# Neighbourhood attention over a 16 by 64 grid: query blocks of 8 grid columns by 16 rows in place of 2 rows by 64 columns

### Which function is being tuned?

```python
row_start = clip(r - 4, 0, 16 - 8)             # 8 rows of keys for a query in row r
col_idx = clip(c - 8, 0, 64 - 16) + arange(16) # 16 columns of keys for a query in column c
s_loc = q . k_window * scale + rpb[d_row + 7, d_col + 15]    # 8 * 16 keys
s_ctx = q . k_context * scale                                # 256 keys
p = softmax(concat(s_loc, s_ctx))
o = p_loc . v_window + p_ctx . v_context
y = o * silu(g)
```

### What was edited?

A query block is now a strip of 8 grid columns by all 16 rows. The keys it needs lie in its own strip and its two neighbours, so a middle block reads 3 tiles of 128 grid keys and an edge block 2, with 2 tiles of context. The logits lie in 640 columns. For this, q, k and v of the grid are written column by column (a strip is contiguous), and the outputs are written back to row order. The bias table is padded to 31 by 31 in DRAM, skewed into rows, and loaded for each of the 8 columns of a strip by one DMA per head, spread over the blocks of the segment before; VectorE reorders it while it adds the mask, and once more for the edge blocks, which come after the six middle blocks. The preparation of the table is taken apart into three steps between weight loads of the first block's stage.

The diff, cut:

```diff
-    first = np.clip(q - 8, 0, 48)
-    inside = (q[None] >= first[:, None]) & (q[None] < first[:, None] + 16)
-    return np.tile(np.where(inside, np.float32(0), np.float32(NEG)), (2, 1)).astype(np.float32)
+    r = np.arange(16)
+    first = np.clip(r - 4, 0, 8)
+    rows = (r[None] >= first[:, None]) & (r[None] < first[:, None] + 8)
+    d = np.arange(24)[None] - 8 - np.arange(8)[:, None]
+    cols = (d >= -8) & (d < 8)
+    both = cols[:, None, :, None] & rows[None, :, None, :]
+    inside = np.concatenate([both.reshape(P, 384), np.tile(rows, (8, 1))], 1)
+    return np.where(inside, np.float32(0), np.float32(NEG)).astype(np.float32)
...
-        N_LOG = 896
-        BT = [[region(25600, 14, 64), region(26496, 14, 64)], [region(21376, 14, 64), region(0, 14, 64)]]
+        N_LOC = 384
+        N_LOG = N_LOC + CTX
+        BT = [[region(25616, 2, N_LOC), region(26384, 2, N_LOC)], [region(21376, 2, N_LOC), region(0, 2, N_LOC)]]
-        NMASK = region(25232, 64)
-        PAD = region(28944, 6, P)
-        rpb_pad = dram("rpb_pad", (2, 6, 15, P))
-        rpb_skew = dram("rpb_skew", (2, 6, 64, 15, 64))
+        NMASK = region(27792, N_LOC + 16)
+        PAD = region(28944, 6, 31)
+        rpb_pad = dram("rpb_pad", (2, 6, 31, 31))
+        rpb_skew = dram("rpb_skew", (2, 6, 16, 16, 31))
-        ROWS = S // 64
-        ORDER2 = (0, 1, 6, 7, 2, 3, 4, 5, 8, 9)
-        EDGES, GRID_BLOCKS = 4, 8
+        ORDER2 = (1, 2, 3, 4, 5, 6, 0, 7, 8, 9)
+        GRID_BLOCKS, FIRST_EDGE = 8, 6
...
-            return row_start(2 * b), row_start(2 * b + 1) + 8 - row_start(2 * b)
+            first = max(b - 1, 0)
+            return first, min(b + 2, GRID_BLOCKS) - first
         def tiles_of(n):
             first, count = window_of(n)
-            return [(first // 2 + i, i) for i in range((count + 1) // 2)] + [(8, 5), (9, 6)]
+            return [(first + i, i) for i in range(count)] + [(8, 3), (9, 4)]
+        def bias_of(bt, n):
+            first, count = window_of(n)
+            at = P if first == 0 and count == 2 else 0
+            return bt[:, 0, at:at + P * count]
+        def by_column(v):
+            return v.rearrange("p (a k) -> p k a", k=24)
+        def strips(v):
+            return v[:, 0:S].rearrange("p (c r) -> p r c", r=16)
+        def grid_block(v, b):
+            return v[:, 0:S].rearrange("p (r c) -> p c r", c=64)[:, 8 * b:8 * b + 8, :]
...
-            for h in range(6):
-                sp.dma_start(PAD[0:15, h, 48:79], io["na_rpb_2"][l, h]).then_inc(n_bias, 16)
-            sp.wait_ge(n_bias, 16 * 6 * (l + 1))
-            sp.dma_start(rpb_pad[l].rearrange("h a k -> a h k"), PAD[0:15]).then_inc(n_padded, 16)
+            sp.dma_start(PAD[8:23, :, 0:31], io["na_rpb_2"][l].rearrange("h a k -> a h k")).then_inc(n_bias, 16)
+        def put_padded(sp, l):
+            sp.wait_ge(n_bias, 16 * (l + 1))
+            sp.dma_start(rpb_pad[l].rearrange("h a k -> a h k"), PAD[0:31]).then_inc(n_padded, 16)
+        def skew_rows(sp, l):
             sp.wait_ge(n_padded, 16 * (7 * l + 1))
             for h in range(6):
                 src = rpb_pad[l, h]
-                sp.dma_start(rpb_skew[l, h].rearrange("q a c -> a q c"),
-                             bass.AP(tensor=src.tensor, offset=src.offset + 63, ap=[[P, 15], [-1, 64], [1, 64]])
+                sp.dma_start(rpb_skew[l, h].rearrange("r (b a) k -> b r (a k)", b=2),
+                             bass.AP(tensor=src.tensor, offset=src.offset + 15 * 31, ap=[[8 * 31, 2], [-31, 16], [1, 8 * 31]])
                              ).then_inc(n_padded, 16)
...
-                    pieces = [(3, 64, S, CTX)]
-                    if count > 8:
-                        pieces = [(3, 0, 64 * first + 512, 64)] + pieces
+                    pieces = [(3, S, CTX)]
                     if count > 0:
-                        pieces = [(2, 0, 64 * first, 512)] + pieces
-                    for bank, to, c0, c in pieces:
+                        pieces = [(2, P * first, P * count)] + pieces
+                    for bank, c0, c in pieces:
                         for h in range(2):
-                            ins = nc.tensor.matmul(psum[:, bank + 2 * h, to:to + c], tq[HALF[h], queries(n)],
+                            ins = nc.tensor.matmul(psum[:, bank + 2 * h, 0:c], tq[HALF[h], queries(n)],
                                                    tk[HALF[h], c0:c0 + c], start=True, stop=True)
...
+                if q < 3:
+                    dst = (tk, tq, tv)[q][:, c0:c0 + c]
+                    if j >= 3 and c0 < S:
+                        dst = strips((tk, tq, tv)[q])[:, c0 // 64:(c0 + c) // 64, :]
+                        src = src.rearrange("p (r c) -> p r c", c=64)
+                    C.activation(dst, src, ACT.Copy, scale=SCALE if (j < 3 and q == 0) or (j >= 3 and q == 1) else 1.0
+                                 ).then_inc(g_evac[n % 2], 1)
...
-                    load_bias(0)
                 for n in range(chunks(l)):
+                    if hp == 2 and n < 8:
+                        load_bias(0, n)
...
-            def load_bias(hp):
+            def load_bias(hp, c):
                 for h in range(2):
-                    src = rpb_skew[l, 2 * hp + h]
-                    for half in range(2):
-                        act.dma_start(BT[hp % 2][h][HALF[half]], src[:, 1 - half:15 - half, :]).then_inc(n_bt[hp % 2], 16)
+                    act.dma_start(BT[hp % 2][h][16 * c:16 * c + 16, 1, :].rearrange("p (a k) -> p a k", k=24),
+                                  rpb_skew[l, 2 * hp + h, :, :, 7 - c:31 - c]).then_inc(n_bt[hp % 2], 16)
...
+                    if hp < 2 and n < 8:
+                        load_bias(hp + 1, n)
...
-                        at = first - 2 * ORDER2[n] + 6
-                        V.tensor_tensor_reduce(log[:, 0:64 * count], flat(2 + 2 * h, 2)[:, 0:64 * count],
-                                               bt[h][:, at:at + count, :].rearrange("p a c -> p (a c)"),
+                        V.tensor_tensor_reduce(log[:, 0:P * count], psum[:, 2 + 2 * h, 0:P * count], bias_of(bt[h], n),
                                                1.0, -3e38, ALU.add, ALU.max, accum_out=st[:, 2:3]).then_inc(u_logits, 1)
-                    V.tensor_reduce(st[:, 3:4], psum[:, 3 + 2 * h, 64:64 + CTX], AX.X, ALU.max).then_inc(u_logits, 1)
+                    V.tensor_reduce(st[:, 3:4], psum[:, 3 + 2 * h, 0:CTX], AX.X, ALU.max).then_inc(u_logits, 1)
...
-                    V.tensor_tensor(Y2[:, hp + 5, queries(n)], psum[:, 3, 384:512], ng[:, queries(n)], ALU.mult).then_inc(u_evac, 1)
+                    y, o, g_ = Y2[:, hp + 5, queries(n)], psum[:, 3, 384:512], ng[:, queries(n)]
+                    if n < GRID_BLOCKS:
+                        b = ORDER2[n]
+                        y, o, g_ = grid_block(Y2[:, hp + 5], b), o.rearrange("p (c r) -> p c r", r=16), grid_block(ng, b)
+                    V.tensor_tensor(y, o, g_, ALU.mult).then_inc(u_evac, 1)
...
-                def mask_middle():
-
+                def mask_edges():
+                    rows = NMASK[:, N_LOC:].rearrange("p (o r) -> p o r", o=1).to_broadcast([P, 24, 16])
                     for h in range(2):
-                        own(V.memset(bt[h][HALF[0], 10, :], NEG))
-                        own(V.memset(bt[h][HALF[1], 2, :], NEG))
+                        own(V.tensor_tensor(bt[h][:, 0].rearrange("p (c r) -> p c r", r=16), by_column(bt[h][:, 1]), rows, ALU.add))
                 dve.wait_ge(v_turned, VT_DONE + 6 * l + 2 * hp + 1)
                 V.tensor_copy(VR2[:, 0:8].rearrange("p a c -> p (a c)"), flat(2, 2)).then_inc(v_rows[1], 1)
                 dve.wait_ge(n_mask, 16 * (l + 1))
-                dve.wait_ge(n_bt[hp % 2], 16 * 4 * ((l + 1) if hp == 1 else 2 * l + hp // 2 + 1))
+                dve.wait_ge(n_bt[hp % 2], 16 * 16 * ((l + 1) if hp == 1 else 2 * l + hp // 2 + 1))
                 for h in range(2):
-                    own(V.tensor_tensor(bt[h], bt[h], NMASK.rearrange("p (o c) -> p o c", o=1).to_broadcast([P, 14, 64]), ALU.add))
+                    own(V.tensor_tensor(bt[h][:, 0].rearrange("p (k a) -> p k a", k=24), by_column(bt[h][:, 1]),
+                                        NMASK[:, 0:N_LOC].rearrange("p (k a) -> p k a", k=24), ALU.add))
...
+                    if hp1 == HP - 2 and j in (1, 5):
+                        pad_rows(sp, (j - 1) // 4)
                     if hp1 == HP - 2 and j in (2, 6):
-                        pad_rows(sp, (j - 2) // 4)
+                        put_padded(sp, (j - 2) // 4)
+                    if hp1 == HP - 2 and j in (4, 8):
+                        skew_rows(sp, (j - 4) // 4)
```

More of the change, by code:

```diff
@@ L103, in window_mask @@
 def window_mask():
-    q = np.arange(64)
-    first = np.clip(q - 8, 0, 48)
-    inside = (q[None] >= first[:, None]) & (q[None] < first[:, None] + 16)
-    return np.tile(np.where(inside, np.float32(0), np.float32(NEG)), (2, 1)).astype(np.float32)
+    r = np.arange(16)
[6 more added lines that the diff above has]
```

(54 more changed lines are left out.)

### What does the profiler show before the change?

The page is one execution under the profiler, slowest core; times in us unless marked ns, Lnnn a source line. Parts: engine busy times, 40 slices in busy tenths (PEclk is TensorE's granted clock), DMA queues, the critical chain, the costliest instruction groups (busy, mean ns, idle before and its releaser), DMA issues.

```text
span 3202.0 us, 49455 instructions
## 1 busy us (share of the span) xinstructions
PE 3132.2 (98%) x19859; PEld 2540.0 (79%) x19859; DVE 1426.4 (45%) x3303; ACT 1243.3 (39%) x2582; POOL 806.2 (25%) x407
## 2 busy tenths in 40 slices
PE   8999999999999998999999999999999999999999
PEld 6877877788887877778887888877888788877787
DVE  3342122221213126489323456545546835554566
ACT  4443444443443434421412433254333423355342
POOL 2155555111111123223244211100223111111231
PEclk9999999999999999999999999999999999999999
DMA  6123313244523234222534311111004231111113
GB/s 195 45 56 85 86 53 90 61 118 144 132 93 88 88 113 130 90 86 86 195 134 152 91 40 47 39 32 32 27 27 128 101 74 46 45 39 32 34 41 145
DMA packets 314858, 267.32 MB, mean 83 GB/s; under 512 B 64133, under 2 KB 277209, under 8 KB 314634
## 3 DMA queue, kind: packets, MB, share of 16 engines
q1 hardware_dynamic: 198970, 133.71, 14.5%
q10 hardware_dynamic: 115664, 130.49, 13.4%
HBM read 220.87 MB, written 48.58 MB: 84 GB/s over the span
## 4 chain that ended last, share of the span: by engine, by line
PE 51%; DVE 4%; ACT 3%; issue 1%; DMA 1%; ACTq 1%; POOL 0%; DVEq 0%; SPq 0%; POOLq 0%
PE psum L1509 25%; PE psum L383 7%; PE psum L308 5%; PE psum L1643 2%; PE psum L1623 2%; PE psum L1632 2%; PE psum L3135 1%; PE psum L1546 1%; DVE act_lo L2536 1%; PE psum L1536 1%; PE psum L3126 1%; PE psum L1552 0%; PE psum L3110 0%; DVE arena L449 0%; PE psum L1579 0%
## 5 line engine op out<-in xcount | busy, mean ns | idle before, releaser
L2716 POOL TENSOR_TENSOR w_lo<-w_raw,w_hi 128x1024 fp32r<-128x1024 f32 x122 | 298.9, 2450 | 1464.0 <-ACT w_hi L3216 750.1
L1509 PE MATMUL psum<-act_hi,w_hi 128*128 128x512 f32 (+1 forms) x1376 | 512.4, 372 | 7.0 <-DVE act_lo L456 3.6
L2886 PE MATMUL psum<-act_hi,w_hi 128*128 128x512 f32 x1280 | 504.9, 394 | 6.8 <-ACT arena L1207 5.7
L2886 PE MATMUL psum<-act_lo,w_hi 128*128 128x512 f32 x1280 | 507.0, 396 | 0.0
L2886 PE MATMUL psum<-act_hi,w_lo 128*128 128x512 f32 x1280 | 503.8, 394 | 0.0
L1509 PE MATMUL psum<-act_lo,w_hi 128*128 128x512 f32 (+1 forms) x1376 | 503.7, 366 | 0.0
L1509 PE MATMUL psum<-act_hi,w_lo 128*128 128x512 f32 (+1 forms) x1376 | 503.4, 366 | 0.0
L1509 PEld LDWEIGHTS psum<-act_hi,w_hi 128*128 128x128 f32 x1376 | 259.9, 189 | 60.2 <-issue 15.0
L3693 DVE CUSTOM_DVE_ANT_0 arena<-psum,arena 128x256 f32<-128x256 f32 (+2 forms) x384 | 103.6, 325 | 456.2 <-PE psum L2935 180.0
L1509 PEld LDWEIGHTS psum<-act_hi,w_lo 128*128 128x128 f32 x1376 | 259.8, 189 | 45.2 <-issue 5.1
L1509 PEld LDWEIGHTS psum<-act_lo,w_hi 128*128 128x128 f32 x1376 | 260.1, 189 | 42.6 <-issue 5.5
(11 more groups left out here) (407 smaller groups left out, 5360.5 us busy)
## 6 DMA issues: line engine op xcount, KB each, us to landing
w_raw<-in_attn_w_in SPq DMA_DIRECT2D x80, 512.0 KB, 3.8
w_raw<-in_w_in SPq DMA_DIRECT2D x64, 512.0 KB, 3.9
spare<-in_w_mod ACTq DMA_DIRECT2D x24, 1024.0 KB, 8.2
x<-arena ACTq DMA_DIRECT2D x24, 512.0 KB, 2.9
arena<-weight_rows ACTq DMA_DIRECT2D x16, 512.0 KB, 6.6
w_raw<-in_ssm_w_in SPq DMA_DIRECT2D x16, 512.0 KB, 3.7
arena<-mc_mat ACTq DMA_DIRECT2D x16, 512.0 KB, 3.6
arena<-x ACTq DMA_DIRECT2D x16, 512.0 KB, 5.4
```

What stands on the lines that cost most here:

```text
L1509: ins = nc.tensor.matmul(psum[:, n % 2, 0:c], w[:, slot % 2, k * P:(k + 1) * P], a[:, k, c0:c0 + c], start=(m == 0), stop=(m == 23))
L2716: G.tensor_tensor(w_lo[:, par], w_raw[:, par], w_hi[:, par].bitcast(F32), ALU.subtract).then_inc(slot_split, 1)
L2886: ins = nc.tensor.matmul(psum[:, h % 2, :], w[:, (3 + j) % 2, k * P:(k + 1) * P], a[:, k, c:c + 512], start=(m == 0), stop=(m == 23))
```

### How fast was the old version?

| quantity | before |
|---|---|
| median of 3 runs | 3204.37 us |
| the profiled execution's own time | 3204.22 us |
| span of the profiled execution | 3202.0 us |
| TensorE matmul busy | 3132.2 us (98%) |
| VectorE busy | 1426.4 us (45%) |
| ScalarE busy | 1243.3 us (39%) |
| GpSimd busy | 806.2 us (25%) |
| granted TensorE clock, mean | 0.996 |

### What was predicted before the run?

TensorE was taken to bound the neighbourhood segments. Transposes 22.9, products 21.4 and scores 22.8 us sum to 67 us; with 3 us given back for short waits, the forecast was 3140 us, range 3128 to 3162.

### What happened to the run time?

New time over old: 0.9879, so faster.

The kernel after takes 3165.3 us (median of 4 runs, 3164.52 to 3168.68), the kernel before 3204.7 us (4 runs): the ratio is 0.9879, 95% interval 0.9867 to 0.9891. The change gains 39 us; 64 were forecast.

What follows compares the result with a forecast made beforehand.

Steps and rivals of the forecast that it cites:

- The main cause of the gain: Neighbourhood segments: TensorE is the bound, so each instruction removed there shortens the kernel by nearly its own busy time.
- The instruction counts: Six segments: 168 fewer tiles; grid scores go from 96 pieces of 512 and 48 of 64 to 72 of 384 and 24 of 256.
- The price of a tile: TensorE in the segments: group busy time over 648, 0.136 us per transpose and 0.128 us per product, for 168 tiles.
- 0.136 us per transpose: TensorE's transposes in the segments: 88.3 us over 648, so 168 fewer tiles save 22.9 us.
- 0.128 per product: TensorE's products with the values in the segments: 82.7 us over 648 matmuls, so 21.4 us go.
- the scores: TensorE's grid scores: 54.2 and 8.0 us now, 39.4 us afterwards by prices per piece, a gain of 22.8 us.
- one strided addition more per head: VectorE in the segments: added work said to be beside TensorE, with no separate price.
- 3 us for all short waits: Whole kernel: 3 us given back from the 67 us gain for new short waits.
- The way to no gain: About 60 blocks: 96 issues and strided writes delay ScalarE, TensorE waits over 1.1 us each; 70 us, 3207 us; chance 0.02 same, 0.03 slower.

### Why was the prediction right in direction and too large in size?

The forecast was 3140 us (3128 to 3162), faster by 64 us; measured were 3165.3 us, faster by 39. The main cause of the gain is as said: TensorE bounds the six neighbourhood segments (one per pair of heads and layer), and the eight blocks of strips read 38 tiles of keys per head and segment, 22 of them grid keys, where the blocks of two full rows read 52, 36 of them grid keys. The instruction counts came out exactly. The segments took 663.3 us before and 619.3 after, and with VectorE's rewrite of the bias for the edge blocks left out 608.3, 55.0 us less than before. What was missed lies in three steps.

**The price of a tile was an average, and what is saved is a margin: 12 of the 25 us missed.** The prediction divided a group's busy time by its count: 0.136 us per transpose, 0.128 per product, and the scores in the same way, shape by shape, 67 us in all. The busy time of a run of instructions holds the end of its last one, over which TensorE already starts the next group. A run of 6 transposes in the kernel before is recorded with 0.82 us, but the projection behind it starts after 0.57:

```profile
2102.13 0.82 PE L1632 MATMUL psum<-ident,arena 128*128 128x128 f32 x6
2102.70 0.47 PE L1509 MATMUL psum<-act_hi,w_hi 128*128 128x512 f32 x1
```

A run of 5 in the changed kernel with the edge rewrite left out:

```profile
2099.91 0.71 PE L1655 MATMUL psum<-ident,arena 128*128 128x128 f32 x5
2100.37 0.47 PE L1534 MATMUL psum<-act_hi,w_hi 128*128 128x512 f32 x1
```

0.82 against 0.71 and 0.57 against 0.46: one tile less is worth 0.11 us. Counted from the start of each instruction to the start of the next, in layer 0's first segment, transposes fell from 13.6 to 10.5 us, products from 13.7 to 10.7 and scores from 14.1 to 11.1, 9.2 us where the prediction had 11.2. Over all six segments transposes fell by 18.5 us (22.9 forecast), products by 18.3 (21.4) and scores by 18.2 (22.8): 55.0 us, just what the segments lost. The scores were the most oversized term, as their shapes also overlap each other: summed by shape they are busy 96.5 us before, together 84.5. With each grid block's first tile turned and multiplied twice more the changed kernel took 40 us more, not the 51 us of the averages; by busy time a further transpose cost 0.107 us and a further product 0.111. The Trainium skill (TensorE: Matmul & The Clock Gate, Step-by-step: what each phase is for) says that the drain of one matmul overlaps the fill of the next, so that a single one costs more than each of a stream; by that rule a removed member of a run saves only its streaming time, and the two traces agree, with 0.11 us saved against the average of 0.136.

**VectorE's added work was called a matter beside TensorE: 11.0 us.** The prediction listed "one strided addition more per head" and gave back 3 us for all short waits. It looked at VectorE's share of busy time, about half, and not at the place: the addition stands directly in front of logits that TensorE soon needs. It cost waits of 0.9, 0.9 and 1.6 us in three segments and, in a fourth, 3.6 us of waits and 6.8 us at half clock (a granted clock of 0.5, 1.2 GHz in place of 2.4). With it left out, the segments are 11.0 us shorter; with it made one block earlier, 7.2 us. The fourth was so dear because GpSimd began to split weights just as VectorE was late: VectorE's 128x1 addition took 1.46 us. Over the whole trace it took 0.15 to 0.16 us in 84 places and 0.29 to 2.08 in the 12 where GpSimd was splitting. That alone cost nothing: with the rewrite left out the same addition took 1.27 us beside GpSimd and TensorE did not wait. So the second of the two waits, 2.1 us, needed both; the first, 1.5 us, is like the 1.6 us of the segment before, where GpSimd was idle at that moment. The Trainium skill (GPSIMD Engine Reference, 1. Specifications) says that GpSimd shares its SBUF interfaces with VectorE and that they contend where VectorE's instruction has two SBUF inputs or uses both ports; the addition has two such inputs, and its slowing agrees.

**A step far from the attention was not priced at all: 6.1 us.** The prediction did not mention that the preparation of the bias table is now taken apart between weight loads. Its skew transfers now run just ahead of the merge weights that the first block reads back from DRAM on the other queue. VectorE starts the merge at 845.3 us in place of 840.6, evacuates late, and TensorE waits 4.5 us, with 3.4 us of half clock behind it. With the preparation put back in one place TensorE does not wait there, and the jump of 6.1 us is gone from the trace. In whole times it is not settled: put back alone, the ratio fell from 0.9879 to 0.9860, with overlapping intervals; put back with the edge rewrite left out as well, the kernel took 0.9837 of the time before, and 0.9833 with the rewrite alone left out. Which of the moved transfers holds the reads up, and how, stays open.

Together: 67 less 12 less 11 less 6.1 is 37.9, and the spans differ by 39.3; the other 1.4 us lie in stages that no edit touches and that differ by some us between traces. Against the last two losses, 17.1 us, the forecast had set 3 us for new short waits.

The way to no gain that the prediction named was 96 small bias loads and strided writes that hold ScalarE back until TensorE waits at every block. It did not happen. With the writes in row order again the segments were 0.6 us shorter, and with the edge rewrite left out, but all 96 loads and the strided writes in, TensorE waited nowhere in layer 1's segments.

### What carries over to other kernels?

Price a removed instruction by the distance between the starts of its neighbours inside a run, not by the group's busy time over its count, and do not add up shapes that overlap; here the forecast of TensorE's part was a fifth too high. When an engine with half its time idle is given more work, ask what stands right behind it in program order and whether another engine slows it at that moment, not what its share is. Follow every DMA that a change moves, also in stages it was not meant for.

### What did the runs show of the hardware?

- A stop of TensorE can cost more than its length, and not the same each time. With 3.6 us of waits in layer 1's second segment the granted clock was 0.5 for 6.8 us in the kernel after and with row-order writes, and for 3.4 us with the tile repeated; with 4.5 us in the first block it was 0.5 for 3.4 us. With the single wait of 1.6 us in layer 1's first segment it stayed at 1.00.
- ScalarE's write of 128x512 took about 1.05 us with a stride of 16 elements between neighbours, and 0.60 us when contiguous; both run off the path.
- VectorE's small operations can be slow beside GpSimd: 1.46 us for 0.16 (128x1 addition) and 2.53 us for 0.55 (128x640 scaling) while GpSimd worked on 128x1024. The slow addition ended at 2926.47 us, GpSimd's instruction at 2926.46. VectorE's 128x1 reciprocal took 0.16 us with and without GpSimd at work.
- Stages that no edit touches move by some us between traces: from 1196 us to 1785 us the offset to the kernel before changed by -0.5 us in the kernel after, -1.0 with both losses taken away, +1.9 with the rewrite one block earlier and +2.7 with row-order writes; the stretch between the two layers' segments took 374.5 to 379.5 us. Differences below 5 us had to be read from the segments, not from the whole time.
